# New step lists for TensorE, ScalarE and VectorE in a six-layer transformer kernel

**Profiler page.** How to read it: one execution, slowest core, us unless ns; L and a number is a source line. 1 busy time by engine, 2 the same in 40 slices (tenths; PEclk the granted TensorE clock), 3 DMA queues, 4 the chain that set the end, 5 groups by cost and what they waited for, 6 DMA issues and landing times.

```text
span 1495.9 us, 19084 instructions
## 1 busy us (share of the span) xinstructions
PE 1440.6 (96%) x7727; PEld 1221.3 (82%) x7727; DVE 981.7 (66%) x1416; ACT 819.4 (55%) x1325; POOL 42.2 (3%) x72
## 2 busy tenths in 40 slices
PE   7999999999999999999999999999999989899998
PEld 6877888878878888887888888778888877888786
DVE  5675656567656655693665565756655698958984
ACT  6685535455534443483454355764544558846883
POOL 3000000000000000000000000000000000102010
PEclk9999999999999999999999999999999999999998
DMA  9433545543434554433445454434554544424430
GB/s 296 169 113 116 209 182 187 207 169 132 151 113 169 209 185 180 175 124 113 170 181 212 169 200 160 161 113 169 193 201 170 193 129 138 169 96 158 151 113 29
DMA packets 119476, 242.13 MB, mean 162 GB/s; under 512 B 3050, under 2 KB 48924, under 8 KB 119388
## 3 DMA queue, kind: packets, MB, share of 16 engines
q1 hardware_dynamic: 117616, 237.25, 44.4%
q0 software_dynamic: 1408, 3.52, 1.0%
q10 hardware_dynamic: 364, 0.13, 0.0%
HBM read 239.84 MB, written 1.05 MB: 161 GB/s over the span
## 4 chain that ended last, share of the span: by engine, by line
PE 83%; DVE 7%; ACT 6%; DMA 3%; issue 1%; SPq 0%; ACTq 0%; DVEq 0%
PE pair L1168 17%; PE pair L1170 17%; PE pair L1169 17%; PE pair L1539 15%; PE pair L1541 8%; DVE wlo L1694 3%; PE pair L1361 3%; PE pair L1262 2%; PE pair L1319 2%; ACT whi L699 2%; DMA raw<-in_diff_w_in 1%; DVE xparts L1730 1%; PE pair L1340 1%; ACT xparts L731 1%; PE pair L1325 1%; DMA raw<-in_w_uq 1%
## 5 line engine op out<-in xcount | busy, mean ns | idle before, releaser
L1694 DVE TENSOR_TENSOR wlo<-raw,whi 128x2048 fp32r<-128x2048 f32 (+2 forms) x240 | 506.8, 2145 | 77.6 <-ACT whi L699 76.6
L699 ACT ACTIVATE whi<-raw 128x2048 fp32r<-128x2048 f32 (+2 forms) x240 | 417.5, 1783 | 81.6 <-DMA raw<-in_mlp_w_down 27.6
L1539 PE MATMUL pair<-xparts,whi 128*128 128x512 f32 x1024 | 260.7, 393 | 7.3 <-DVE xparts L1730 7.1
L1168 PE MATMUL pair<-whi,xparts 128*128 128x512 f32 (+2 forms) x624 | 246.0, 394 | 14.2 <-DVE wlo L1694 9.0
L1168 PE MATMUL pair<-whi,ahi 128*128 128x512 f32 x640 | 252.6, 395 | 0.3
L1169 PE MATMUL pair<-wlo,ahi 128*128 128x512 f32 x640 | 249.6, 390 | 0.0
L1170 PE MATMUL pair<-whi,alo 128*128 128x512 f32 x640 | 249.6, 390 | 0.0
L1170 PE MATMUL pair<-whi,xparts 128*128 128x512 f32 (+2 forms) x624 | 239.1, 383 | 0.0
L1169 PE MATMUL pair<-wlo,xparts 128*128 128x512 f32 (+2 forms) x624 | 238.6, 382 | 0.0
L1539 PEld LDWEIGHTS pair<-xparts,whi 128*128 128x128 f32 x1024 | 184.1, 189 | 44.1 <-issue 6.9
L961 ACT ACTIVATE qkv<-pair 128x512 f32<-128x512 f32 x64 | 38.2, 597 | 274.1 <-PE pair L1541 274.1
(11 more groups left out here) (248 smaller groups left out, 1417.1 us busy)
## 6 DMA issues: line engine op xcount, KB each, us to landing
raw<-in_mlp_w_up SPq DMA_DIRECT2D x32, 2048.0 KB, 8.7
raw<-in_mlp_w_down SPq DMA_DIRECT2D x32, 2048.0 KB, 7.4
raw<-in_diff_w_in SPq DMA_DIRECT2D x22, 1024.0 KB, 7.2
raw<-in_w_in SPq DMA_DIRECT2D x10, 2048.0 KB, 7.7
raw<-in_moba_w_in SPq DMA_DIRECT2D x12, 1024.0 KB, 6.2
raw<-in_diff_w_out SPq DMA_DIRECT2D x4, 2048.0 KB, 7.7
raw<-in_w_uq SPq DMA_DIRECT2D x4, 1152.0 KB, 5.6
raw<-in_moba_w_out SPq DMA_DIRECT2D x2, 2048.0 KB, 8.1
```

The lines of the kernel that those rows point to most:

```text
L699: act.activation(whi[:, s, cols], raw[:, s, cols], ACT.Copy).then_inc(*t["hi_split"].one())
L1168: pe.matmul(dst, x_hi, w_hi, start=first, stop=False)
L1539: pe.matmul(pair[f % 2][:, f // 2, :], w_hi[:, k, f * P:(f + 1) * P], xparts[:, k, :, :].rearrange("p a n -> p (a n)"), start=k == 0, stop ...
L1694: dve.tensor_tensor(wlo[:, s, cols], raw[:, s, cols], whi[:, s, cols].bitcast(FP32), ALU.subtract)\
```

**Timings so far.**

- time, median of 3 (lowest to highest): 1501.93 us (1498.43 to 1503.74)
- time of the profiled execution: 1497.7 us
- its span: 1495.9 us
- TensorE busy: 1440.6 us (96%)
- VectorE busy: 981.7 us (66%)
- ScalarE busy: 819.4 us (55%)
- mean granted TensorE clock: 0.987 of full
- chain that ended last: TensorE 83%, VectorE 7%, ScalarE 6%, DMA 3%

**Reference program.**

```python
def first_block(x, ...):                      # four layers
    h = x
    for i in range(4):                        # mixers: differential, MoBA, banded (SWA), differential
        a = rms_norm(h, attn_norm_g[i])
        h = h + mixer_i(a)                    # w_in, rotary, masked softmax attention, w_out
        h = h + sqrelu_mlp(rms_norm(h, mlp_norm_g[i]), w_up[i], w_down[i])
    return rms_norm(h, final_norm_g)

def _layer(x, ...):                           # two layers of the second kind
    proj = rms_norm(x) @ w_in                 # 3104 columns, split into ten parts
    y_conv = conv_branch(a, a_glu) * silu(z_conv)    # gated, 31 taps, layer norm, silu, 256x256 product
    y_mla = mla_branch(c_q, c_kv, k_rope) * silu(z_mla)   # latent q and kv, 8 heads, causal attention
    y_sg = sgu_branch(u_sg, v_sg) * silu(z_sg)       # gelu, layer norm, 128x128 token mixing
    y = concat(rms_norm(y_conv), rms_norm(y_mla), rms_norm(y_sg))
    return x + y @ w_out
```

**Modification.** Nine lists are written anew: those of TensorE, ScalarE and VectorE for the MoBA mixer, the banded mixer and the layers of the second kind. The operations and their operands are the same; their order on each engine differs. In the layers of the second kind TensorE turns the convolution's input after six eighths of block 1 and not five, turns the first heads ahead of block 9 and not inside it, turns the convolution's operand ahead of the second heads, and turns the first probabilities inside block 10; the closing `mix`, `turn` and `y` steps stand in another order; many `split` steps stand elsewhere. The diff below has the lists of the second kind of layer in full and TensorE's list of the MoBA mixer; MoBA's other lists and those of the banded mixer are left out.

```diff
--- before.py
+++ after.py
...
         def moba_tensor_steps():
 
             def part(what, b, first, last):
                 return [(what, b, e) for e in range(first, last)]
 
-            steps = part("in", 0, 0, 8) + part("in", 1, 0, 5) + [("heads", 0)] + part("in", 1, 5, 8) + part("in", 2, 0, 1)
-            steps += [("scores", 0)] + part("in", 2, 1, 5) + [("turn", 0)] + part("in", 2, 5, 6) + [("scores", 1)]
-            steps += part("in", 2, 6, 8) + [("mix", 0)] + part("in", 3, 0, 3) + [("heads", 1), ("turn", 1)] + part("in", 3, 3, 4)
-            steps += [("mix", 1)] + part("in", 3, 4, 5) + [("scores", 2), ("features", 0)] + part("in", 3, 5, 8)
-            steps += part("in", 4, 0, 1) + [("turn", 2)] + part("in", 4, 1, 2) + [("heads", 2), ("scores", 3)] + part("in", 4, 2, 8)
-            steps += [("turn", 3)] + part("in", 5, 0, 1) + [("scores", 4)] + part("in", 5, 1, 8)
-            steps += [("mix", 2), ("turn", 4), ("mix", 3), ("heads", 3), ("features", 1), ("mix", 4)]
-            steps += [("scores", 5), ("scores", 6)] + part("out", 0, 0, 3) + [("turn", 5), ("turn", 6)] + part("out", 0, 3, 4)
-            steps += [("scores", 7), ("mix", 5), ("mix", 6)] + part("out", 0, 4, 6) + [("features", 2), ("turn", 7)]
-            steps += part("out", 0, 6, 7) + [("mix", 7)] + part("out", 0, 7, 8) + part("out", 1, 0, 1) + [("features", 3)]
-            steps += part("out", 1, 1, 8)
+            steps = part("in", 0, 0, 8) + part("in", 1, 0, 6) + [("heads", 0)] + part("in", 1, 6, 8)
+            steps += part("in", 2, 0, 1) + [("scores", 0)] + part("in", 2, 1, 4) + [("turn", 0)] + part("in", 2, 4, 7)
+            steps += [("scores", 1)] + part("in", 2, 7, 8) + [("mix", 0)] + part("in", 3, 0, 1) + [("turn", 1)]
+            steps += part("in", 3, 1, 2) + [("heads", 1)] + part("in", 3, 2, 4) + [("scores", 2)] + part("in", 3, 4, 8)
+            steps += [("turn", 2)] + part("in", 4, 0, 1) + [("mix", 1)] + part("in", 4, 1, 3) + [("heads", 2)]
+            steps += part("in", 4, 3, 4) + [("mix", 2), ("scores", 3)] + part("in", 4, 4, 6) + [("features", 0)]
+            steps += part("in", 4, 6, 8) + part("in", 5, 0, 3) + [("turn", 3)] + part("in", 5, 3, 4) + [("scores", 4)]
+            steps += part("in", 5, 4, 7) + [("turn", 4)] + part("in", 5, 7, 8)
+            steps += [("mix", 3), ("scores", 5), ("heads", 3), ("features", 1), ("mix", 4)] + [("scores", 6)]
+            steps += part("out", 0, 0, 2) + [("turn", 5)] + part("out", 0, 2, 3) + [("scores", 7), ("turn", 6)]
+            steps += part("out", 0, 3, 4) + [("mix", 5), ("mix", 6)] + part("out", 0, 4, 5) + [("features", 2)]
+            steps += part("out", 0, 5, 6) + [("turn", 7)] + part("out", 0, 6, 7) + [("mix", 7)] + part("out", 0, 7, 8)
+            steps += part("out", 1, 0, 2) + [("features", 3)] + part("out", 1, 2, 8)
             return steps
...
         def tensor_steps():
 
             def part(what, b, first, last):
                 return [(what, b, e) for e in range(first, last)]
 
-            steps = part("in", 0, 0, 8) + part("in", 1, 0, 5) + [("conv_in", 0)] + part("in", 1, 5, 8)
-            steps += part("in", 2, 0, 8) + part("in", 3, 0, 8) + part("in", 4, 0, 2) + [("latents", 0)]
-            steps += part("in", 4, 2, 8) + part("in", 5, 0, 1) + [("conv_norm", 0)] + part("in", 6, 0, 1)
-            steps += part("in", 7, 0, 1) + part("in", 8, 0, 1) + part("in", 9, 0, 2) + [("heads", 0)] + part("in", 9, 2, 8)
-            steps += [("scores", 0), ("heads", 1), ("conv_operand", 0)] + part("in", 10, 0, 8)
-            steps += [("turn", 0), ("heads", 2), ("scores", 1), ("mix", 0), ("pw", 0), ("sgu_mix", 0), ("heads", 3), ("scores", 2), ("turn", 1), ("mix", 1), ("scores", 3), ("turn", 2), ("y", 0), ("mix", 2), ("turn", 3)]
-            steps += part("out", 0, 0, 1) + [("mix", 3)] + part("out", 0, 1, 7) + [("y", 1)] + part("out", 0, 7, 8)
-            steps += part("out", 1, 0, 8)
+            steps = part("in", 0, 0, 8) + part("in", 1, 0, 6) + [("conv_in", 0)] + part("in", 1, 6, 8)
+            steps += part("in", 2, 0, 8) + part("in", 3, 0, 8) + part("in", 4, 0, 1) + [("latents", 0)]
+            steps += part("in", 4, 1, 8) + part("in", 5, 0, 1) + part("in", 6, 0, 1) + [("conv_norm", 0)]
+            steps += part("in", 7, 0, 1) + part("in", 8, 0, 1) + [("heads", 0)] + part("in", 9, 0, 8)
+            steps += [("conv_operand", 0), ("heads", 1), ("scores", 0)] + part("in", 10, 0, 5) + [("turn", 0)]
+            steps += part("in", 10, 5, 8) + [("heads", 2), ("scores", 1), ("pw", 0), ("mix", 0), ("sgu_mix", 0)]
+            steps += [("heads", 3), ("scores", 2), ("turn", 1), ("scores", 3), ("turn", 2)]
+            steps += [("mix", 1), ("y", 0), ("turn", 3), ("mix", 2), ("mix", 3)] + part("out", 0, 0, 5) + [("y", 1)]
+            steps += part("out", 0, 5, 8) + part("out", 1, 0, 8)
             return steps
 
         def scalar_steps():
 
-            steps = [("split", 0), ("split", 1), ("in_results", 0), ("glu", 0), ("split", 0)]
+            steps = [("in_results", 0), ("split", 0), ("split", 1), ("glu", 0), ("split", 0)]
             steps += [("split", 1), ("conv_in", 0), ("in_results", 1), ("split", 0), ("split", 1)]
-            steps += [("in_results", 2), ("split", 0), ("split", 1), ("in_results", 3), ("split", 0)]
-            steps += [("split", 1), ("latents", 0), ("latents", 1), ("latents_root", 0), ("in_results", 4)]
-            steps += [("gelu", 0), ("split", 0), ("shared", 0), ("split", 1), ("in_results", 5)]
-            steps += [("prepsq", 0, 0), ("in_results", 6), ("prepsq", 1, 0), ("split", 0), ("split", 1)]
-            steps += [("conv_norm", 0), ("prep_root", 0, 0), ("prep_root", 1, 0), ("in_results", 7), ("split", 0)]
-            steps += [("prepsq", 0, 1), ("split", 1), ("split", 0), ("in_results", 8), ("prepsq", 1, 1)]
-            steps += [("split", 1), ("heads", 0), ("split", 0), ("split", 1), ("prep_root", 0, 1)]
-            steps += [("v_norm", 0), ("conv_silu", 0), ("in_results", 9), ("heads", 1), ("prep_root", 1, 1)]
-            steps += [("conv_operand", 0), ("scores", 0), ("split", 0), ("turn", 0), ("heads", 2)]
-            steps += [("in_results", 10), ("gates", 0), ("pw", 0), ("scores", 1), ("heads", 3)]
-            steps += [("turn", 1), ("branches", 0), ("scores", 2), ("split", 1), ("turn", 2)]
-            steps += [("scores", 3), ("y", 0), ("turn", 3), ("split", 0), ("split", 1)]
-            steps += [("branches", 1), ("y", 1), ("sgu_mix", 0), ("outputs", 0), ("outputs", 1)]
-            steps += [("out_results", 0), ("split", 0), ("split", 1)]
+            steps += [("in_results", 2), ("in_results", 3), ("split", 0), ("split", 1), ("split", 0)]
+            steps += [("latents", 0), ("latents", 1), ("latents_root", 0), ("in_results", 4), ("split", 1)]
+            steps += [("gelu", 0), ("split", 0), ("split", 1), ("shared", 0), ("in_results", 5)]
+            steps += [("prepsq", 0, 0), ("in_results", 6), ("split", 0), ("split", 1), ("prepsq", 1, 0)]
+            steps += [("conv_norm", 0), ("prep_root", 0, 0), ("prep_root", 1, 0), ("in_results", 7), ("prepsq", 0, 1)]
+            steps += [("split", 0), ("in_results", 8), ("split", 1), ("prepsq", 1, 1), ("heads", 0)]
+            steps += [("split", 0), ("split", 1), ("prep_root", 0, 1), ("v_norm", 0), ("conv_silu", 0)]
+            steps += [("in_results", 9), ("heads", 1), ("prep_root", 1, 1), ("scores", 0), ("conv_operand", 0)]
+            steps += [("split", 0), ("turn", 0), ("split", 1), ("split", 0), ("heads", 2)]
+            steps += [("in_results", 10), ("gates", 0), ("split", 1), ("scores", 1), ("pw", 0)]
+            steps += [("heads", 3), ("turn", 1), ("branches", 0), ("scores", 2), ("turn", 2)]
+            steps += [("scores", 3), ("y", 0), ("turn", 3), ("out_results", 0), ("split", 0)]
+            steps += [("branches", 1), ("sgu_mix", 0), ("split", 1), ("outputs", 0), ("outputs", 1)]
+            steps += [("y", 1), ("split", 0), ("split", 1)]
             return steps
 
         def vector_steps():
             steps = [("in_results", 0), ("in_results", 1), ("in_results", 2), ("in_results", 3), ("in_results", 4)]
             steps += [("in_results", 5), ("in_results", 6), ("in_results", 7), ("in_results", 8), ("in_results", 9)]
             steps += [("in_results", 10), ("split", 0), ("split", 1), ("glu", 0), ("split", 0)]
-            steps += [("split", 1), ("conv_in", 0), ("taps", 0, 16), ("split", 0), ("split", 1)]
-            steps += [("taps", 16, 20), ("split", 0), ("split", 1), ("taps", 20, 22), ("split", 0)]
-            steps += [("taps", 22, 24), ("latents", 0), ("latents", 1), ("taps", 24, 31), ("split", 1)]
+            steps += [("split", 1), ("conv_in", 0), ("taps", 0, 16), ("split", 0), ("taps", 16, 20)]
+            steps += [("split", 1), ("taps", 20, 22), ("taps", 22, 24), ("split", 0), ("latents", 0)]
+            steps += [("latents", 1), ("split", 1), ("taps", 24, 31), ("split", 0), ("split", 1)]
```

(67 more changed lines are left out.)

**After the run.** Run time stayed within half a per cent, down by 0.31%.

The changed kernel takes 1492.34 us (median of 18, 1490.62 to 1498.99) and the kernel before 1498.96 us (median of 18, 1497.23 to 1503.74). The ratio is 0.9969, with a 95% interval of 0.9959 to 0.9979: by it some 4.7 us are gained, with 3.1 to 6.1 us as bounds. The medians lie 6.6 us apart and the means 5.5 us, so the size of the gain is known to a few microseconds only. The profiled execution took 1492.14 us, with a span of 1490.3 us.

A forecast was written before the change was run, and what follows sets the result against it. The prediction took the kernel to be bound by TensorE. It summed 3 us of idle and 2 us of clock from the second layers and 1 us from the mixers: 1501.9 - 6 = 1496 us, range 1483 to 1505 us.

The forecast's parts named there:

- only TensorE's idle time and clock could be won: Whole kernel: matrix products are fixed, so only TensorE's idle time and below-full clock can be won; ceiling 28 us.
- One microsecond of idle time: MoBA and banded mixers: some 2 to 3 us idle over both, of which 1 us was taken as gain.
- 3 us of idle time and 2 us of clock: Gain taken from the two second layers, out of 14.1 us idle and at most 13.8 us of missing clock.
- The four late slices that carried the sum: Second layers: four 30 us slices, TensorE busy 26.56, 26.78, 27.30, 25.25 us, clock 0.94, 0.77, 0.94, 0.89.
- the first of that list, for split weights: Second layers: TensorE's waits for split weights from VectorE, 7.3 us over the two layers.
- Turning the first heads ahead of the tenth block: Second layers: gives TensorE something to do in the wait for split weights, about 1 us in each layer.
- half of the wait for the exponentials would be hidden: Second layers: first probabilities inside the eleventh block and spread closing mixes hide perhaps half of the 2.3 us wait.
- The feared other side: Closing softmax chain and last splits left bare: 5 us more idle per layer, lower clock, 1511 us; slower by over 0.3%: 0.15.

The follow-up runs named there:

- the first four experiments: Kernel before with: second-layer lists alone, ratio 0.9964; convolution wait filled with useless products, 0.9983; convolution input an eighth later, 0.9985; first heads ahead of block 9, 1.0022.

**Why the prediction was right in its sum, and which of its steps failed.**

The forecast was 1496 us, 6 us gained, in a range of 1483 to 1505 us, with 0.52 on faster by over 0.3%. Measured were 1492.34 us, and a ratio of 0.9969, or 4.7 us (6.6 us between the medians). Some of this agreement is luck. The forecast started from 1501.9 us, the median of three executions, where 18 give 1498.96 us; the gain of 0.31%, with 0.21% to 0.41% as bounds, lies on the line of 0.3%; and the 6 us were added up from terms other than those that the traces show, as the points below tell.

The main cause: TensorE ran at half clock behind a wait that the change shortens, and now runs the same products there at full clock. In the profiled executions its busy time in the first of the two layers of the second kind fell from 146.95 to 141.50 us for the same 777 matmuls, and that is 5.5 of the 7.3 us that the two layers gained. The place where experiments show it is this: in that first layer TensorE waited 3.70 us for the convolution's input, and behind that wait its clock was at half for almost 7 us (0.89 over the 30 us from 1200). From the first transpose behind the wait to the thirteenth product after it 6.04 us passed, where it takes 3.26 us at full clock: the clock cost 2.8 us. The change turns this input an eighth of a block later; the wait became 3.13 us, and in the profiled execution the clock behind it stayed full. That one move alone gave a ratio of 0.9985 (2.2 us), and filling the same wait with 14 products of no use, with no step moved, gave 0.9983 (2.5 us). So some 2.8 of the 5.9 us that this layer gained are the clock behind this one wait.

A second stretch can be read in the traces. Before, a wait of 2.3 us for split weights ahead of block 9 (the tenth) was followed by half clock in both layers, and from the first product behind it to the first behind the heads' transposes 5.25 us passed; at full clock, in the first layer of the kernel with the convolution's wait filled, the same steps took 3.64 us. The two ends of the stretch, in the kernel before and then at full clock:

```profile
1263.69 0.50 PE L1168 MATMUL pair<-whi,xparts 128*128 128x512 f32 x1 [2.30 <-DVE wlo L1694]
...
1268.94 0.48 PE L1168 MATMUL pair<-whi,xparts 128*128 128x512 f32 x1
```

```profile
1260.49 0.50 PE L1168 MATMUL pair<-whi,xparts 128*128 128x512 f32 x1 [2.25 <-DVE wlo L1698]
...
1264.13 0.47 PE L1168 MATMUL pair<-whi,xparts 128*128 128x512 f32 x1
```

In the changed kernel the clock is full there in both layers (1.00 from 1260 and from 1410 us, 0.94 before): 1.6 us each. No run changes this stretch alone in the way the whole change does, so this part is read and not shown. The rest of the first layer's gain, some 1.5 us, was not taken apart further; nor were the 1.4 us of the second layer, where the closing steps run longer at half clock than before (10 us against 7 us).

Point by point:

- That only TensorE's idle time and clock could be won, since the products are fixed, held: both kernels have 7727 matmuls, and TensorE's busy time fell from 1440.6 to 1438.4 us over the whole span.
- One microsecond of idle time was forecast to come out of the MoBA and banded mixers. It is not in the traces: MoBA gave 1.5 us (124.38 to 122.88) and the banded mixer lost 1.6 us (84.78 to 86.34). With the mixers' old lists and the other new ones the kernel has a ratio of 0.9964, against 0.9969 for the whole change; these intervals are too wide to tell 1 us by themselves.
- From the two layers of the second kind 3 us of idle time and 2 us of clock were forecast. The two terms were the wrong way round for the profiled executions; for the average execution the clock is worth about 3 us by an estimate given below, and the two are nearer to each other. Idle time fell by 0.5 and 0.9 us (13.2 to 12.7, 14.2 to 13.3), and busy time at the same work by 5.5 and 0.5 us; what is missing of the clock in the first layer fell by about 7 us (12 to 5.1 us). The four late slices that carried the sum left out the slice from 1200 us, where the longest wait of these layers stood: the wait for the convolution's input, 4.1 us over both layers, is second in the list of TensorE's waits, and the forecast names only the first of that list, for split weights, and the 2.3 us of the exponentials.
- Turning the first heads ahead of the tenth block was forecast to win 1 us in each layer. Made alone it lost time, ratio 1.0022: the wait of 2.3 us became 4.74 us, as ScalarE had not yet emptied the accumulator banks that the heads go to. In the whole change ScalarE's copies come sooner, and the step costs nothing. But no idle time is won: the waits around it in the first of the layers (1.49 us ahead of block 8, 1.09 us ahead of the heads, against 0.24 us ahead of block 8 and 2.30 us ahead of block 9) sum to what they were. What this place brought in the traces is the clock behind it, the 1.6 us above, where the forecast had priced the step as idle time.
- That half of the wait for the exponentials would be hidden held and more (2.3 to 0.6 us), but the gain was given back: 3.4 us in each layer ahead of the last scores, behind a half split that VectorE now does first. With that split put back behind the last heads this wait fell to 1.6 us and that for the exponentials rose to 3.7 us over both layers; the two layers took 310.5 us, not 310.7 us, with 1.6 us of half clock in the first of them that the other trace does not have.
- The feared other side, 5 us more idle in the closing steps of each layer at a lower clock and 1511 us in all, came in part: the new wait of 3.4 us stands there, and the closing steps run some 10 us at half clock in each layer. Before they ran some 14 us at half in the first layer and 7 us in the second, so one gained and the other lost; in the second layer this low stretch is as long as the two stretches before together.

What stays open is the share of the clock in an average execution. The mean granted clock over all executions is 0.9882 before (35 executions beside the first four experiments), 0.9888 in the changed kernel (18, run at another time) and 0.9902 with the second layers' lists alone (12, beside the 35). The first and the last of these, which ran side by side, differ by 0.0020 of the span, an estimate of 3 us of clock out of the 5.4 us that this kernel gained by its ratio of 0.9964; the rest would be idle time. Between 0.9882 and 0.9888 it would be 1 us only, but what the kernel before had beside the changed kernel, where it took 1.7 us longer in the mean than in those 35, is not known. So the 5.5 us of the traces are more than the clock brought on average. The changed kernel's executions spread from 1490.6 to 1499.0 us, the longer ones at a clock of 0.985 to 0.989; with its remaining wait of 3.13 us filled, five lay between 1490.8 and 1493.1 us. So the wait of 3.13 us probably still brings the low clock in some executions, and this may be part of why the ratio shows 4.7 us where the layers' traces show 7.3 us. It can't be all: half clock behind this wait cost 2.8 us in the kernel before and 1.6 us in the trace of the changed kernel with the half split put back, and the spread is 8 us. One trace of each kernel can't settle it.

**What to carry to other kernels.**

Price a wait of TensorE with what its clock does behind it, and look at every slice whose clock is below full, not only at those late in a layer: here the slice from 1200 us, with TensorE busy for 26.30 of 30 us and a clock of 0.89, was emptier than three of the four slices that carried the sum. The wait in it was 3.7 us, and the clock behind it cost 2.8 us more. Filling one wait with products of no use is a cheap way to tell the two prices apart, and timing the same steps at either clock is a sharper one than the length of a whole layer. And a step moved ahead on one engine can cost time, as here, if the engine that frees its bank is not moved with it.

**What the runs showed of the hardware.**

The granted clock of TensorE has two levels in these rows, full and half (1.00 and 0.50 in windows of 1 us): a product of 512 columns takes 0.39 us at one and 0.63 us at the other in the records, which overlap, and from the start of one to the start of the next it is 0.23 and 0.43 us. The clock fell to half behind a wait of 3.70 us, did not fall behind 2.43 us or 0.61 us at the same place, and behind 3.1 us it stayed full in two traces and fell in a third (3.15 us of wait, and 0.94 from 1200 to 1230 us, or some 3.6 us at half). The wait alone does not settle it: in the kernel with the wait of 3.70 us filled by products of no use, a wait of 2.3 us ahead of block 9 was followed by half clock in the second layer (0.83 from 1410 to 1420 us) and not in the first (1.00 from 1260 to 1270 us). The closing steps of the kernel before, with waits of 0.8 to 1.7 us and small products between them, ran some 14 us at half in the first layer and 7 us in the second; in the changed kernel, behind a wait of 3.4 us, it was some 10 us in each, and still 10 us where that wait was 1.6 us.

The Trainium skill, "TensorE: Matmul & The Clock Gate", section "What's actually happening", says that "the default state is throttled, and activity releases the throttle", with 1.2 and 2.4 GHz as the two levels. The trace agrees: the useless products alone kept 1.00 in the window from 1200 us where it had been 0.89.
